# Last stage of a mixture-of-experts layer: two accumulators summed by TensorE in PSUM, the second read earlier

## The edit

Whole blocks now add all of their rows to accumulator a; only pairs still use b. The table of blocks is shifted by one whole block, so that it ends with a pair and two whole blocks instead of two whole blocks, a pair and one whole block. SyncE reads b into xres (the slot of the weights no longer in use) once the last pair has been added, and a into xm once the last block has been added, without GpSimd's signal f_st, unless blocks overflowed. TensorE multiplies both by the identity and sums them in PSUM, into all eight banks. VectorE takes the statistics and ScalarE the normalisation from PSUM; VectorE does all multiplications and additions of ln2, and GpSimd does none.

```diff
@@ -85,8 +85,9 @@
     pairs = [((p, 0), (p + 1, 0)) for p in range(FIXED + WIDE + PLAIN, E, 2)]
     blocks = [((0, 0), (0, 1)), ((1, 0), (1, 1)), ((0, 2), (1, 2))]
     while pairs or plain:
-        blocks += pairs[:1] + plain[:2]
-        pairs, plain = pairs[1:], plain[2:]
+        take = 1 if len(plain) % 2 else 2
+        blocks += pairs[:1] + plain[:take]
+        pairs, plain = pairs[1:], plain[take:]
         if len(pairs) == 7:
             blocks += wide
             wide = []
@@ -95,6 +96,7 @@
 
 BLOCKS = block_table()
 NB = len(BLOCKS)
+LAST_PAIR = max(i for i, blk in enumerate(BLOCKS) if blk[0][0] != blk[1][0])
 LOADS = []
 for _blk in BLOCKS:
     for _pos, _ in _blk:
@@ -213,7 +215,8 @@
         mixA = xm[:, 1024:4096].rearrange("p (c t) -> p c t", c=6)
         mixP = pmix[:, :].rearrange("p (c t) -> p c t", c=2)
         lnA = xm[:, 0:1024]
-        acc_b = [ring[:, 8192 + D * t:8192 + D * t + D] for t in range(NT)]
+        acc_a = [xm[:, D * t:D * t + D] for t in range(NT)]
+        acc_b = [xres[:, D * t:D * t + D] for t in range(NT)]
         xg = [xm[:, 0:1024], xm[:, 1024:2048], cm[:, 0:1024], att[:, 0:1024]]
         ysb = [xm[:, 2048:3072], xm[:, 3072:4096]]
         cmT = cm[:, :].rearrange("p (c t) -> p c t", c=DC)
@@ -318,8 +321,8 @@
         ov_turn, row_moves = sem("ov_turn"), sem("row_moves")
         f_acc = [sem(f"f_acc{i}") for i in range(NT)]
         f_st, f_sum, f_norm, f_out, f_stored = sem("f_st"), sem("f_sum"), sem("f_norm"), sem("f_out"), sem("f_stored")
-        dve_c, pool_c, ovd_c, f_in, f_mul = (sem(n) for n in (
-            "dve_chain", "pool_chain", "over_chain", "f_in", "f_mul"))
+        dve_c, pool_c, ovd_c, f_in, f_b = (sem(n) for n in (
+            "dve_chain", "pool_chain", "over_chain", "f_in", "f_b"))
 
 
         x_v = a["x"].rearrange("o (t p) d -> p (o t) d", p=P)
@@ -475,6 +478,10 @@
             for j in range(NGU, E):
                 sp.wait_ge(gu_mm, LAST_USE[j - NGU] + 1)
                 load_gu(j)
+            sp.wait_ge(gu_mm, LAST_USE[max(range(4 if NGU == 5 else 5, E, NGU))] + 1)
+            sp.wait_ge(scattered, 16 * (LAST_PAIR + 1))
+            for t in range(NT):
+                sp.dma_start(acc_b[t], acc_rows[SEQ + P * t:SEQ + P * t + P, :]).then_inc(f_b, 16)
             n_over = []
             over_count(sp, n_over)
 
@@ -509,10 +516,11 @@
             each_part(sp, n_over, part)
 
 
-            sp.wait_ge(f_st, 1)
+            sp.wait_ge(scattered, 16 * NB)
+            with sp.If(n_over[0] > 0):
+                sp.wait_ge(f_st, 1)
             for t in range(NT):
-                sp.dma_start(xm[:, D * t:D * t + D], acc_rows[P * t:P * t + P, :]).then_inc(f_acc[t], 16)
-                sp.dma_start(acc_b[t], acc_rows[SEQ + P * t:SEQ + P * t + P, :]).then_inc(f_acc[t], 16)
+                sp.dma_start(acc_a[t], acc_rows[P * t:P * t + P, :]).then_inc(f_acc[t], 16)
             for t in range(NT):
                 sp.wait_ge(f_out, t + 1)
                 sp.dma_start(out[0, P * t:P * t + P, :], xm[:, D * t:D * t + D]).then_inc(f_stored, 16)
@@ -586,9 +594,10 @@
                 if i:
                     pool.wait_ge(scattered, 16 * i)
                 pool.sem_inc(row_moves, 1)
-                nc.gpsimd.indirect_dma_start(out=acc_rows,
+                rows = SEQ if whole(i) else 2 * SEQ
+                nc.gpsimd.indirect_dma_start(out=acc_rows[0:rows, :],
                                              out_offset=bass.IndirectOffsetOnAxis(ap=sidx[:, i % 2:i % 2 + 1], axis=0),
-                                             in_=ysb[i % 2], in_offset=None, bounds_check=2 * SEQ - 1, oob_is_err=False,
+                                             in_=ysb[i % 2], in_offset=None, bounds_check=rows - 1, oob_is_err=False,
                                              compute_op=ALU.add).then_inc(scattered, 16)
 
             for t in range(NT):
@@ -629,24 +638,15 @@
                     pool.sem_inc(ov_turn, 1)
                 pool.wait_ge(ov_y, j + 2)
                 pool.sem_inc(row_moves, 1)
-                nc.gpsimd.indirect_dma_start(out=acc_rows,
+                nc.gpsimd.indirect_dma_start(out=acc_rows[0:SEQ, :],
                                              out_offset=bass.IndirectOffsetOnAxis(ap=sidx[:, 0:1], axis=0),
-                                             in_=ysb[0], in_offset=None, bounds_check=2 * SEQ - 1, oob_is_err=False,
+                                             in_=ysb[0], in_offset=None, bounds_check=SEQ - 1, oob_is_err=False,
                                              compute_op=ALU.add).then_inc(ov_scat, 16)
             each_part(pool, n_over, part)
             with pool.If(n_over[0] > 0):
                 pool.wait_ge(ov_scat, n_over[0] * 16)
                 pool.sem_inc(row_moves, 1)
-            nc.gpsimd.memset(gidx[:, 0:1], 0).then_inc(f_st, 1)
-
-
-            for t in range(1, NT, 2):
-                pool.wait_ge(f_acc[t], 32)
-                nc.gpsimd.tensor_tensor(xm[:, D * t:D * t + D], xm[:, D * t:D * t + D], acc_b[t], ALU.add).then_inc(f_sum, 1)
-            for t in range(1, NT, 2):
-                pool.wait_ge(f_norm, t + 1)
-                pool.wait_ge(ld_ln2, 32)
-                nc.gpsimd.tensor_tensor(xm[:, D * t:D * t + D], xm[:, D * t:D * t + D], ln2[:, 0:D], ALU.mult).then_inc(f_mul, 1)
+                pool.sem_inc(f_st, 1)
 
 
         @block.scalar
@@ -848,7 +848,7 @@
                 root(fvar[:, 2 * g:2 * g + 2])
                 act.wait_ge(f_in, g + 1)
                 for t in (2 * g, 2 * g + 1):
-                    nc.scalar.activation(xm[:, D * t:D * t + D], xm[:, D * t:D * t + D], ACT.Identity,
+                    nc.scalar.activation(acc_a[t].rearrange("p (b n) -> p b n", b=2), PS3[:, 2 * t:2 * t + 2, :], ACT.Identity,
                                          bias=fb[:, 2 * t + 1:2 * t + 2], scale=fb[:, 2 * t:2 * t + 1]).then_inc(f_norm, 1)
 
 
@@ -1295,6 +1295,20 @@
                 pe.wait_ge(ov_y, j + 1)
                 swiglu_out(hTe[0], dn_w[slot]).then_inc(ov_dn, 1)
             each_part(pe, n_over, part)
+            with pe.If(n_over[0] > 0):
+                pe.wait_ge(ov_y, n_over[0] + 1)
+
+
+            pe.wait_ge(y_out, NB)
+            pe.wait_ge(f_b, 16 * NT)
+            for t in range(NT):
+                for q in range(2):
+                    mm(PS[2 * t + q], ident, acc_b[t][:, 512 * q:512 * q + 512], start=True, stop=False)
+            for t in range(NT):
+                pe.wait_ge(f_acc[t], 16)
+                for q in range(2):
+                    last = mm(PS[2 * t + q], ident, acc_a[t][:, 512 * q:512 * q + 512], start=False, stop=True)
+                last.then_inc(f_sum, 1)
 
 
         @block.vector
@@ -1670,7 +1684,8 @@
                 m = i % 4
                 if i >= 2:
                     dve.wait_ge(scattered, i * 16 - 16)
-                V.tensor_scalar(sidx[:, i % 2:i % 2 + 1], iw[:, 2 * m:2 * m + 1], con[:, C_DST:C_DST + 1], None, ALU.add).then_inc(places_done, 1)
+                V.tensor_scalar(sidx[:, i % 2:i % 2 + 1], iw[:, 2 * m:2 * m + 1],
+                                2.0 * SEQ if whole(i) else con[:, C_DST:C_DST + 1], None, ALU.add).then_inc(places_done, 1)
 
             def rows_out(i):
                 if i < 2:
@@ -1756,7 +1771,7 @@
                 with dve.If(j + 2 < n_over[0]):
                     over_select(j + 2)
                 dve.wait_ge(ov_turn, j + 1)
-                V.tensor_scalar(sidx[:, 0:1], over_i, con[:, C_DST:C_DST + 1], None, ALU.add).then_inc(ovd_c, 1)
+                V.tensor_scalar(sidx[:, 0:1], over_i, 2.0 * SEQ, None, ALU.add).then_inc(ovd_c, 1)
                 dve.wait_ge(ovd_c, j * 3 + 3)
                 dve.wait_ge(ov_dn, j + 1)
                 V.tensor_tensor(ysb[0].rearrange("p (b n) -> p b n", b=2), PS3[:, 4:6, :], g2v, ALU.mult).then_inc(ov_y, 1)
@@ -1769,14 +1784,9 @@
             def final_stats(g):
                 ts = (2 * g, 2 * g + 1)
                 for t in ts:
-                    z = xm[:, D * t:D * t + D]
-                    if t % 2:
-                        dve.wait_ge(f_sum, t // 2 + 1)
-                    else:
-                        dve.wait_ge(f_acc[t], 32)
-                        link(V.tensor_tensor(z, z, acc_b[t], ALU.add))
+                    dve.wait_ge(f_sum, t + 1)
                     for h in range(2):
-                        last = V.bn_stats(fbn[:, 12 * t + 6 * h:12 * t + 6 * h + 6], xm[:, D * t + 512 * h:D * t + 512 * h + 512])
+                        last = V.bn_stats(fbn[:, 12 * t + 6 * h:12 * t + 6 * h + 6], PS[2 * t + h])
                 link(last)
                 for t in ts:
                     last = V.bn_aggr(fmv[:, 2 * t:2 * t + 2], fbn[:, 12 * t:12 * t + 12].rearrange("p (c s) -> p c s", c=2))
@@ -1789,12 +1799,9 @@
                                        ALU.mult, ALU.mult).then_inc(f_in, 1)
 
             def final_out(t):
-                z = xm[:, D * t:D * t + D]
-                if t % 2:
```

(7 more changed lines are left out.)

## The program it belongs to

```
for each expert e, block of rows tok with weights wr:
    rows = xpad[tok]
    y = (silu(rows @ w_gate[e]) * (rows @ w_up[e])) @ w_down[e]
    out[tok] += y * wr
ffn = out[:T] + shared                       # T = 512 tokens, D = 1024
x_new = layer_norm(ALPHA * x_mid + g2 * ffn, ln2_g, ln2_b)
```

## The kernel as it stood

| | before |
|---|---|
| median of three runs | 1154.02 us (1148.32 to 1154.53) |
| profiled execution, its own time | 1156.71 us |
| its span | 1154.8 us |
| PE busy | 1007.4 us (87%) |
| VectorE busy | 476.0 us (41%) |
| GpSimd busy | 243.2 us (21%) |
| PE's waits for expert weights, 380 to 1120 us | 41.0 us in 6 waits, longest 10.2 us |
| last matmul of the kernel begins its group | 1107.55 us |
| last down-projection result written to its tile (VectorE) | 1111.29 us |
| scale and shift of the last two tiles ready (VectorE) | 1142.43 us |
| 1124 to 1155 us: VectorE, ScalarE, GpSimd busy | 18.68, 5.15, 10.94 us |
| granted TensorE clock at 1084 to 1112, 1112 to 1124, 1124 to 1155 us | 1.00, 0.57, 0.50 |

### Its profile

The page is one execution under the profiler, slowest core; times in us unless marked ns, Lnnn a source line. Parts: engine busy times, 40 slices in busy tenths (PEclk is TensorE's granted clock), DMA queues, the critical chain, the costliest instruction groups (busy, mean ns, idle before and its releaser), DMA issues.

```text
span 1154.8 us, 12616 instructions
## 1 busy us (share of the span) xinstructions
PE 1007.4 (87%) x4354; PEld 505.2 (44%) x4355; DVE 476.0 (41%) x1137; ACT 227.7 (20%) x416; POOL 243.2 (21%) x138
## 2 busy tenths in 40 slices
PE   5898878999899989999969979889999996999940
PEld 3344535777445534444434434334444442444410
DVE  0347856777265662233222313313333321332216
ACT  2124444555300201111101101101111110111101
POOL 1036767000000010221212212111221211221113
PEclk9799988999999998999989989989999998999975
DMA  9914425400300456899999989989679997999515
GB/s 362 392 59 173 179 85 233 178 2 1 117 19 37 164 214 244 306 400 376 389 355 392 381 317 373 393 309 356 191 249 408 391 379 293 396 377 346 189 37 202
DMA packets 55910, 296.37 MB, mean 257 GB/s; under 512 B 12066, under 2 KB 12322, under 8 KB 28834
## 3 DMA queue, kind: packets, MB, share of 16 engines
q1 hardware_dynamic: 32228, 199.02, 43.0%
q10 hardware_dynamic: 8640, 62.92, 13.2%
q0 software_dynamic: 14976, 33.59, 11.8%
HBM read 280.79 MB, written 35.65 MB: 274 GB/s over the span
## 4 chain that ended last, share of the span: by engine, by line
PE 59%; DMA 25%; DVE 9%; issue 3%; ACT 2%; SPq 1%; POOL 0%; POOLq 0%; DVEq 0%; ACTq 0%
DMA ring<-in_w_up_dram 18%; PE psum L1071 14%; PE psum L1213 11%; PE psum L1077 6%; PE psum L1047 5%; DVE stat L1350 4%; DMA xm<-h_rows,gidx 4%; PE psum L976 3%; PE psum L937 3%; PE psum L1231 3%; PE psum L988 3%; PE psum L1000 3%; PE psum L1189 3%; DMA ring<-in_w_in_dram 1%; DMA xres<-in_x_dram 1%
## 5 line engine op out<-in xcount | busy, mean ns | idle before, releaser
L1071 PE MATMUL psum<-ring,lnr 128*128 128x512 f32 x416 | 184.4, 597 | 0.2 <-issue 0.2
L1213 PE MATMUL psum<-ring,lnr 128*64 128x512 f32 x480 | 131.4, 635 | 22.1 <-DMA ring<-in_w_up_dram 22.1
L589 POOL DMA_INDIRECT acc_rows<-xm,sidx x52 | 83.0, 1597 | 281.5 <-DVE sidx L1673 238.4
L1661 DVE SCALAR_TENSOR_TENSOR pmix<-psum,iw,pmix 128x256 f32<-128x256 f32 x52 | 25.2, 484 | 271.5 <-ACT pmix L826 271.5
L1071 PEld LDWEIGHTS psum<-ring,lnr 128*128 128x128 f32 x416 | 77.9, 192 | 88.2 <-issue 88.2
L1680 DVE TENSOR_TENSOR xm<-psum,bc 128x1024 f32<-128x1024 f32 x52 | 63.7, 1225 | 98.5 <-PE psum L1077 67.2
L809 ACT ACTIVATE lnr<-psum 128x512 f32<-128x512 f32 x104 | 56.4, 595 | 233.2 <-PE psum L1189 233.2
L543 POOL TENSOR_TENSOR bc<-ring,bc 128x4096 f32<-128x4096 f32 x8 | 72.9, 9114 | 106.4 <-ACT ring L692 106.4
L826 ACT ACTIVATE pmix<-psum 128x256 f32<-128x256 f32 x52 | 19.9, 383 | 370.7 <-PE psum L1071 214.7
L1077 PE MATMUL psum<-ring,vr 128*128 128x512 f32 x200 | 92.3, 604 | 0.0
L1213 PEld LDWEIGHTS psum<-ring,lnr 128*64 128x64 f32 x480 | 41.3, 146 | 88.1 <-issue 88.1
(11 more groups left out here) (243 smaller groups left out, 1329.0 us busy)
## 6 DMA issues: line engine op xcount, KB each, us to landing
ring<-in_w_gate_dram SPq DMA_DIRECT2D x52, 1024.0 KB, 14.1
ring<-in_w_up_dram SPq DMA_DIRECT2D x52, 1024.0 KB, 33.5
ring<-in_w_down_dram ACTq DMA_DIRECT2D x30, 1024.0 KB, 10.9
kq<-in_w_down_dram ACTq DMA_DIRECT2D x30, 1024.0 KB, 12.5
ring<-in_w_mod_dram SPq DMA_DIRECT2D x8, 2048.0 KB, 7.2
xres<-in_w_gate_dram SPq DMA_DIRECT2D x12, 1024.0 KB, 15.8
xres<-in_w_up_dram SPq DMA_DIRECT2D x12, 1024.0 KB, 30.5
ring<-in_w_mod_dram SPq DMA_DIRECT2D x8, 1024.0 KB, 8.9
```

The lines of the kernel that those rows point to most:

```text
L589: nc.gpsimd.indirect_dma_start(out=acc_rows, out_offset=bass.IndirectOffsetOnAxis(ap=sidx[:, i % 2:i % 2 + 1], axis=0), in_=ysb[i % 2], in ...
L1071: last = mm(PS[bank].rearrange("p (u f) -> p u f", u=2), lhs(c), w[:, :, c, :], start=(c == 0), stop=(c == DC - 1))
L1213: last = mm(PS[i % 2][r, :].rearrange("p (u f) -> p u f", u=2), x[:, P * c + HALF * h:P * c + HALF * h + HALF], w[h][:, :, c, :], start=(c ...
```

## Expected

The stream of expert weights was taken to bound the kernel up to the last blocks, then one chain from last scatter to stores. Earlier, halved reads end VectorE at 1141.8 instead of 1151.63, 9.8 us less: 1144.5 us, range 1138 to 1151.

## On the chip

The edit hardly moved the run time (-0.49%).

| | before | after |
|---|---|---|
| median (22 runs each) | 1155.26 us | 1149.82 us |
| ratio of the times | | 0.9951, 95% interval 0.9934 to 0.9968 |
| profiled execution's span | 1154.8 us | 1142.6 us |
| last y written (VectorE, end) | 1112.52 us | 1105.82 us |
| last scatter issued | 1113.38 us | 1108.29 us |

The kernel is faster by 0.49%, about 5.7 us of 1155.26. The two profiled executions differ by 12.2 us, but 6.7 us of that lie ahead of the last y.

The account below looks back on a forecast made before the run.

Parts of the forecast that it names:

- the gain of 9.8 us that was forecast: End of the kernel: VectorE's last operation ends at 1141.8 us instead of 1151.63, with the stores following as before.
- The reads start 3.7 us earlier after the last scatter: After the last scatter: SyncE waits for the scatter itself, not GpSimd's signal, so reads start about 3.7 us earlier.
- TensorE's sum is hidden but for about 1 us: After a's reads: two added matmuls per tile, 0.6 us each, perhaps twice that at the lower clock; about 1 us shows.
- The step from the read's issue to the last scale: Reads of a, sums, statistics and scales at the end: last scale ready near 1132.4 us instead of 1142.4.
- The early read of accumulator b may hold back a scatter by a microsecond: In the last blocks, where queues are nearly idle: the reads of b may delay a scatter by a microsecond.
- The new order of blocks moves the stream of weights by nothing, plus or minus 3 us: Up to the last blocks: same bytes and matmuls, so the last weights come at the same time, plus or minus 3 us.
- The rival that the prediction named: Around the wide blocks or the end: shifted table adds a 10 us wait, giving about 1156 us; no chance of its own.
- VectorE's last eight operations take 9.4 us: End of the kernel: VectorE's eight last operations, 1.18 us each, take 9.4 us and end at 1141.8 us.

## Looking back

### Why the prediction was right in its direction and too large in its size

**What made the kernel faster.** The main cause is that the accumulator is read earlier after the last scatter: SyncE waits for the scatter itself and not for GpSimd, which first walks through its branches for overflowing blocks. With GpSimd's signal put back alone, the tail (last block's result written, to the end of VectorE's last operation) grew from 33.71 to 37.27 us, 3.56 us of the 5.40 that it had gained, and the ratio to the kernel before went from 0.9951 to 0.9978. The rest is a net sum. The stretch from the issue of the read to the last scale (the factors of the normalisation for the last two tiles) fell by 3.80 us, from 19.03 to 15.23. Two changes fall together there, and it is not shown how the 3.80 us divide between them: only half the bytes are left to read (the last tile was in 13.0 us after the first issue before, at most 7.3 us after), and GpSimd no longer adds two of the four tiles (its additions took 2.34 and 3.06 us and stood in the chain of waits before, where an addition on VectorE takes 1.2). Against these gains stand 1.61 us of a later last scatter and 0.39 us in VectorE's last operations. The half that is read early has to be through before the last scatter: with the old order of blocks and all the rest of the change, the early read (of accumulator b) and the last scatter met, that scatter took 10.0 us instead of 6.2, TensorE's sum of b then held up that of a, and the kernel took 1155.21 us, a ratio of 0.9998 to the kernel before.

**The time.** 1144.5 us was forecast, with 1138 to 1151; 1149.82 us was measured, in the range but near its upper end. Of the gain of 9.8 us that was forecast, 5.4 came in the tail. Of the 4.4 us that are missing, 2.5 lie in the step in which TensorE sums and 1.6 in a later last scatter; the other two steps make up 0.3. The ratio of 0.9951 is a gain of 0.49%, just inside the half per cent that 82% of the chances lay beyond.

**The reads start 3.7 us earlier after the last scatter, because SyncE no longer waits for GpSimd.** Right: 3.60 us.

**TensorE's sum is hidden but for about 1 us.** This step failed. The prediction took one row's 0.6 us as the time of a whole 128x512 matmul in float32. The trace has two records for each, and eight such matmuls took 7.11 us at the full clock, 0.89 us each and 1.8 us for a tile. It also counted the low clock as at most a doubling of that small number. TensorE stood idle for 4.34 us before a came, the granted clock was 0.50 from 1118 to 1122 us, and the first tile's sum took 3.88 us. The step from the read's issue to the last scale was forecast 6.3 us shorter (19.0 to 12.7) and measured 3.80 shorter (to 15.23). With four matmuls of no use that kept TensorE busy until a arrived, the clock stayed at 1.00 and the step took 13.28 us, so 1.95 of the missing 2.5 us are the clock; what the other half microsecond is, no run shows. By the Trainium skill, FP8 and Floating Point Precision, section TensorE Precision Notes, a true float32 product takes four passes through the array. By that, an estimate for 512 columns is 4 x 512 / 2.4 GHz = 0.85 us, and the trace agrees with 0.89. By the Trainium skill, TensorE: Matmul & The Clock Gate, section What's actually happening, the clock follows how busy the array has been recently; the trace agrees, with 1.00 up to the idle time and 0.50 after it.

**The early read of accumulator b may hold back a scatter by a microsecond.** The last scatter did come 1.61 us later after the last result, but the cause given was wrong, and the forecast sum had nothing for it. With the early read left out altogether the gap of the last two scatters was still 7.06 us (6.95 with it, 5.35 before). The shifted table puts a fuller block second to last. In this input the last pair adds only 19 rows, while the whole blocks at the end add 60 and 55 (so many packets of a row of 4 KB each scatter has in the trace). The pair's scatter lands in 4.4 us and the one of 60 rows in 6.0, and each scatter waits for the one before. With the shifted table alone the kernel before had the same gap, 7.17 us, and a tail 1.82 us longer.

**The new order of blocks moves the stream of weights by nothing, plus or minus 3 us.** Right: with only the new order put into the kernel before, the ratio was 1.0011 (0.9994 to 1.0028), which is 1.3 us longer, and the tail alone was 1.8 us longer. The rival that the prediction named, a new wait of 10 us for weights, didn't come: these waits sum to 37.7 us in the profile after (five, the longest 12.8) and to 41.0 before (six, the longest 10.2).

**VectorE's last eight operations take 9.4 us.** 9.59 us; before, the six there took 9.20 with GpSimd at work beside them. Leaving GpSimd out of these multiplications cost 0.39 us. Leaving it out of the additions may have gained: its two additions stood on the chain before, as said above, but no run puts them back.

**The sum on TensorE, after which the change is named, carries none of the gain that can be seen.** With the sum of all four tiles on VectorE instead, the tail was 33.91 us against 33.71 with TensorE, and the ratio 0.9952 against 0.9951.

### What to carry to other kernels

Before arithmetic is moved to another engine at the end of a kernel, look at what starts the last transfer: here a wait on an engine that was only walking through branches was worth 3.56 us, and the new place of the additions 0.2. Data that is complete early should be read early, but the read has to be over before the next transfer on the critical path begins. If TensorE is called on after a pause, cost its first matmuls at the low clock, from rows that say how many records make up one matmul, or give it something to do until the data comes.

### What the hardware showed that I had not expected

- A plain read of 2 MB on SyncE's queue and an indirect adding scatter of 55 rows on GpSimd's, issued 0.90 us apart, took 10.3 and 10.0 us; with no read beside it, in the changed kernel, this scatter takes 6.2. By the Trainium skill, DMA: Bandwidth & Descriptors, section Issuing engines are not separate DMA queues, transfers of different issuing engines run on the same 16 DMA engines and interleave; this run agrees.
- A scatter of 19 rows took 4.4 to 4.7 us and one of 55 or 60 rows 6.0 to 6.3: by these, most of the time doesn't depend on the rows, but the difference was enough to decide whether it hid behind a down projection.
- One float32 matmul of 128x512 stands in the trace as two records of 0.59 us that overlap. The mean of a group is not the time of one matmul; its span over its matmuls is (7.11 us for eight).
